# A hybrid decoder step: the MLP's up projection in 16 pairs of seven block products, the norm factor on the down units, the single-token state behind the delta rule

## The edit

The up projection takes its units in 16 pairs. In a pair the weights of two row tiles by two column tiles form a 2x2 block matrix (four such pairs of row tiles are summed), and the tokens are halved (260 and 260) so that the activations form one too. The product of the two is made of seven block products instead of eight (the Winograd form of Strassen's scheme): four sums of weight blocks for each pair, four sums of activation blocks made once, and sums of the results. A block product is 12 matmuls of 260 columns, so a pair has 84 matmuls in place of 96. The four weight sums of a pair are made by GpSimd (`weight_sums`), which also makes three of the four sets of activation sums and, in three groups of four, the additions of the down units to `ht`. The partial results are kept by ScalarE from PSUM in `tp` and added by VectorE. A pair's weights land in one of two buffers `wp` (1 MB each); split weights have three slots. The last block product of a pair (`late_block`) runs in the next pair, or, for the fourth of a group, within the first down unit. The loops are written out.

The factor `rb` is no longer multiplied into u but into each down unit's sum (`td`), since it is constant along the channels. Its reciprocal is cut in four parts, one in each of the first four pairs.

The single tokens' state update is made in four quarters, in tiles that lie elsewhere: the first two are loaded before the last value pages, and the work runs behind the delta rule, beside the last gates and the merge units.

```diff
+F_A11, F_A12, F_A22, F_S1, F_S2, F_S3, F_S4 = range(7)
+B_11, B_T1, B_T2, B_22, B_21, B_T3, B_T4 = range(7)
+BIG_CHUNKS, CHUNKS_M = 20, 24
...
-        state = at("state", [P, NS * HA, DA], F32, r2)
-        dbc = at("dbc", [P, DA, NS * HA], F32, r2 + 16640)
+        state = at("state", [P, 2, 8, DA], F32, r1 + 33280)
+        dbc = at("dbc", [P, 2, DA, 8], F32, r1 + 41472)
...
-        rel = at("rel", [P, 2, NT], F32, r1 + 39520)
-        uu = at("uu", [P, 2, NT], F32, r1 + 43680)
+        xf_h = at("xf_h", [P, 4, 7, HALF_T], F32R, split_at + 16384)
+        xf_l = at("xf_l", [P, 4, 7, HALF_T], F32R, r1 + 33280)
+        w2_h = at("w2_h", [P, KT, P], F32R, r2)
+        w2_l = at("w2_l", [P, KT, P], F32R, r2 + 4096)
+        t4_h = [at("t4_h0", [P, 4, P], F32R, r2 + 8192), at("t4_h1", [P, 4, P], F32R, ht_at - 4160)]
+        t4_l = [at("t4_l0", [P, 4, P], F32R, r2 + 10240), at("t4_l1", [P, 4, P], F32R, ht_at - 2112)]
+        xt = at("xt", [P, 2, 7, HALF_T], F32, r2 + 12288)
+        rel = at("rel", [P, 2, 4, HALF_T], F32, r2 + 12288)
+        td = at("td", [P, 2, NT], F32, r2 + 20608)
+        tp = at("tp", [P, 2, 3, HALF_T], F32, r2 + 26848)
+        sqh = at("sqh", [P, 2, NT], F32, r2 + 26848)
+        ssum = at("ssum", [P, NT], F32, ht_at + KT * NT * 4 + 1024)
+        wp = [at("wp0", [P, 7, 4, P], F32, r1 + 62400), at("wp1", [P, 7, 4, P], F32, 16512)]
...
+            block_order += [("p1_done", m), ("p5_done", m)] + [("p4_done", m - 1)] * (m % 4 > 0)
+            block_order += [("p6_done", m), ("p3_done", m), ("p2_done", m), ("p7_done", m)] + [("p4_done", m)] * (m % 4 == 3)
...
+        def pair_high(act, m, s):
+            raw = pair_raw(m)
+            act.wait_ge(S["t_out"], 4 * m + (2, 3, 1, 4)[s])
+            if s < 3:
+                slot_free(act, big_of(m, s))
+                act.activation(high_slot(big_of(m, s)), raw[:, 2 * s:2 * s + 2].rearrange("p b i c -> p (b i) c"),
+                               ACT.Copy).then_inc(S_hi, 1)
+            else:
+                if m >= 2:
+                    act.wait_ge(*late("block_done", block_at("p4_done", m - 1)))
+                act.activation(t4_h[m % 2][:], raw[:, B_T4], ACT.Copy).then_inc(S_hi, 1)
+        def pair_low(dve, m, s):
+            raw = pair_raw(m)
+            dve.wait_ge(S_hi, U_MLP + chunk_of(m, s) + 1)
+            if s < 3:
+                f = big_of(m, s)
+                dve.tensor_tensor(low_slot(f), raw[:, 2 * s:2 * s + 2].rearrange("p b i c -> p (b i) c"),
+                                  high_slot(f).bitcast(F32), ALU.subtract).then_inc(S_lo, 1)
+            else:
+                dve.tensor_tensor(t4_l[m % 2][:], raw[:, B_T4], t4_h[m % 2][:].bitcast(F32), ALU.subtract).then_inc(S_lo, 1)
...
+                if b == 7:
+                    sp.wait_ge(S["s_out"], NCH)
                     sp.wait_ge(qb_kept, 32)
-                    sp.dma_start(state[:], state_delta[0].rearrange("b h d e -> d (b h) e")).then_inc(st_landed, 16)
-                    sp.dma_start(dbc[:].rearrange("p e n -> p (e n)"),
-                                 bc(qb_dram.rearrange("(o b) c -> o (b c)", o=1), [P, NS * WB])).then_inc(st_landed, 16)
+                    load_state(0)
+                    load_state(1)
...
+                if u - U_MERGE in (1, 3):
+                    q = (u - U_MERGE) // 2
+                    store_state(q)
+                    sp.wait_ge(sd_stored, 16 + 16 * q + 16)
+                    load_state(q + 2)
...
+                if i < 4:
+                    up = w_up[0].rearrange("(i t p) c -> t p i c", t=2, p=P)
+                    col = (4 * g + i) * 2 * P
+                    for blk, t, c in ((B_11, 0, col), (B_T1, 0, col + P), (B_22, 1, col + P), (B_21, 1, col)):
+                        sp.dma_start(wp[n % 2][:, blk], up[t, :, :, c:c + P]).then_inc(wp_landed[n % 2], 16)
...
+            def weight_sums(m, first=0, last=4):
+                if first == 0:
+                    n = 8 * (m // 4) + m % 4
+                    g.wait_ge(wp_landed[n % 2], 16 + 64 * (n // 2 + 1))
+                raw = pair_raw(m)
+                for i, (out, a, b) in enumerate(((B_T3, B_22, B_T1), (B_T1, B_T1, B_11), (B_T2, B_22, B_T1), (B_T4, B_21, B_T2))):
+                    if first <= i < last:
+                        if i >= 2:
+                            g.wait_ge(S["t_out"], 4 * m + i)
+                        g.tensor_tensor(raw[:, out], raw[:, a], raw[:, b], ALU.subtract).then_inc(S["t_out"], 1)
+            for i in range(3):
+                g.wait_ge(*late("x_scaled", 2 * i + 2))
+                f = xt[:, i % 2]
+                g.tensor_tensor(f[:, F_S3], f[:, F_A11], f[:, F_S1], ALU.subtract)
+                link(g.tensor_tensor(f[:, F_S1], f[:, F_S1], f[:, F_A22], ALU.add))
+                link(g.tensor_tensor(f[:, F_S2], f[:, F_S1], f[:, F_A11], ALU.subtract))
+                g.tensor_tensor(f[:, F_S4], f[:, F_A12], f[:, F_S2], ALU.subtract).then_inc(S["forms_added"], 1)
+                if i == 1:
+                    weight_sums(0)
+            for m in range(PAIRS):
+                if m % 4:
+                    weight_sums(m)
+                if m % 4 < 3 or m == PAIRS - 1:
+                    continue
+                for d in range(8 * (m // 4), 8 * (m // 4) + 8):
+                    g.wait_ge(*late("ts_out", d + 1))
+                    g.tensor_tensor(ht[:, d % 8], ht[:, d % 8], td[:, d % 2], ALU.add).then_inc(S["h_out"], 1)
+                    if d % 8 == 5:
+                        weight_sums(m + 1, 0, 2)
+                    if d % 8 == 6:
+                        weight_sums(m + 1, 2, 4)
...
-            def mlp(g, last=False):
-                for i in range(16):
-                    if 1 <= i <= 8:
-                        act.wait_ge(S["uu_ready"], g * 8 + i)
-                        A(mh[:, i - 1], uu[:, (i - 1) % 2], ACT.Copy).then_inc(S["uh_out"], 1)
-                    if not (last and i >= 14):
-                        split_high(act, U_MLP + i + 2, g * 16)
-                    if i < 8:
-                        act.wait_ge(unit_done, g * 16 + (U_MLP + i + 1))
-                        A(rel[:, i % 2], unit_ps((U_MLP + i) % 2), ACT.Relu).then_inc(S["rel_out"], 1)
-                        act.wait_ge(S["rel_out"], g * 8 + (i + 1))
-                        A(rel[:, i % 2], rel[:, i % 2], ACT.Square).then_inc(S["relsq_out"], 1)
...
+                i, odd = divmod(j, 2)
+                if j < 6:
+                    split_high(act, U_OUT + j + 2)
+                else:
+                    pair_high(act, 0, j - 6)
+                if j < 7:
+                    square(j, j + 1)
+                else:
+                    act.wait_ge(S["h_out"], 8)
+                if i >= 2 and not odd:
+                    act.wait_ge(*late("forms_l", 2 * i - 2))
+                A(xt[:, i % 2, 1:3] if odd else xt[:, i % 2, 0:4:3], ht[:, j].rearrange("p (a c) -> p a c", a=2), ACT.Copy,
+                  scale=fw[:, R_N2 + j:R_N2 + j + 1]).then_inc(S["x_scaled"], 1)
+                if odd:
+                    act.wait_ge(*late("x_scaled", j + 1))
+                    forms_high(i, 0, 3)
+                elif i:
+                    forms_b(i - 1)
+            square(7, 8)
+            forms_b(3)
...
+            def kept_sums(m, slot, src, after):
+                act.wait_ge(*late("block_done", block_at(after, m + 1)))
+                if m == 0:
+                    act.wait_ge(S["ssum_ready"], 8)
+                if m >= 2:
+                    act.wait_ge(S["sqa_out"], m - 1)
+                A(tp[:, m % 2, slot], src, ACT.Copy).then_inc(S["kept_out"], 1)
+            def late_squares(m):
+                act.wait_ge(*late("block_done", block_at("p4_done", m + 1)))
+                A(rel[:, m % 2, 2], x_bank(m), ACT.Relu).then_inc(S["c21_out"], 1)
+                act.wait_ge(*late("c21_out", m + 1))
+                act.wait_ge(S["rel_out"], m + 1)
+                A(rel[:, m % 2, 2:4], rel[:, m % 2, 2:4], ACT.Square).then_inc(S["relsq_out"], 1)
...
+            for m in range(PAIRS):
+                g, r = divmod(m, 4)
+                if m == 0:
+                    pair_high(act, 0, 2)
+                kept_sums(m, 0, x_bank(m), "p1_done")
+                pair_high(act, m, 3)
+                kept_sums(m, 2, z_bank, "p5_done")
+                if r < 3:
+                    pair_high(act, m + 1, 0)
+                else:
+                    down_high(act, 8 * g)
+                if r:
+                    late_squares(m - 1)
+                    u_high(m - 1, 0)
+                kept_sums(m, 1, x_bank(m), "p6_done")
+                if r:
+                    u_high(m - 1, 1)
+                if r < 3:
+                    pair_high(act, m + 1, 1)
+                else:
+                    down_high(act, 8 * g + 1)
+                act.wait_ge(*late("c_out", c_at("c22_out", m + 1)))
+                if m >= 2:
+                    act.wait_ge(S["ul_out"], 2 * m - 2)
```

(203 more changed lines are left out.)

238 lines of the change are left out of this document (148 added, 90 removed).

## What the kernel has to compute

```python
def merge_and_mlp(x, y_a, y_b, gate_a, gate_b, w_out, norm2_w, w_up, w_down):
    mixed = jax.nn.sigmoid(gate_a) * y_a + jax.nn.sigmoid(gate_b) * y_b
    h = x + mixed @ w_out
    u = jnp.square(jax.nn.relu(rmsnorm(h, norm2_w) @ w_up))
    return h + u @ w_down

def gated_delta_recurrent(q, k, v, g, beta, s0):      # the 8 single tokens
    def step(state, xs):
        qt, kt, vt, gt, bt = xs
        state = state * jnp.exp(gt)[..., None, None]
        kv = jnp.einsum('bhd,bhde->bhe', kt, state)
        state = state + kt[..., :, None] * ((vt - kv) * bt[..., None])[..., None, :]
        return state, jnp.einsum('bhd,bhde->bhe', qt, state)
```

## The kernel as it stood

| | |
|---|---|
| time, median of 3 (lowest to highest) | 960.09 us (959.72 to 961.59) |
| the profiled execution: its span, the only time recorded of it | 958.9 us |
| mean granted TensorE clock | 0.993 |
| TensorE matmul busy (PE) | 931.3 us, 97% |
| VectorE (DVE), ScalarE (ACT), GpSimd (POOL) busy | 514.8, 400.1, 237.0 us |
| the chain that ended last: PE, DVE, ACT, POOL | 89%, 4%, 2%, 2% |
| of it the matmul line of all units, L462 | 72% |
| HBM read, written | 146.51 MB, 8.95 MB |

### Its profile

The page is one execution under the profiler, slowest core; times in us unless marked ns, Lnnn a source line. Parts: engine busy times, 40 slices in busy tenths (PEclk is TensorE's granted clock), DMA queues, the critical chain, the costliest instruction groups (busy, mean ns, idle before and its releaser), DMA issues.

```text
span 958.9 us, 21255 instructions
## 1 busy us (share of the span) xinstructions
PE 931.3 (97%) x8658; PEld 877.0 (91%) x8658; DVE 514.8 (54%) x716; ACT 400.1 (42%) x694; POOL 237.0 (25%) x140
## 2 busy tenths in 40 slices
PE   6999999999997998999999999999999999999997
PEld 6999999998986776678899999999999999999997
DVE  5237598988887644332256657743443344334444
ACT  7435545556753455422222334422442145124433
POOL 2006975667779002000000004570000000000000
PEclk9999999999997999999999999999999999999999
DMA  8666696676686388679634942323333332253312
GB/s 251 175 229 209 206 305 191 194 221 194 202 261 195 100 253 275 217 239 294 198 89 133 284 119 82 107 79 102 89 88 89 98 98 88 88 150 113 94 37 89
DMA packets 184173, 156.50 MB, mean 163 GB/s; under 512 B 9217, under 2 KB 146123, under 8 KB 183702
## 3 DMA queue, kind: packets, MB, share of 16 engines
q1 hardware_dynamic: 165126, 141.33, 48.0%
q10 hardware_dynamic: 18968, 14.07, 4.8%
HBM read 146.51 MB, written 8.95 MB: 162 GB/s over the span
## 4 chain that ended last, share of the span: by engine, by line
PE 89%; DVE 4%; ACT 2%; POOL 2%; DMA 1%; issue 1%; SPq 1%; ACTq 0%; DVEq 0%
PE ps L462 72%; PE ps L2152 3%; PE ps L2161 3%; PE ps L2004 2%; PE ps L1823 2%; POOL ring L775 1%; PE ps L1971 1%; PE ps L2174 1%; PE ps L1994 1%; PE ps L2228 1%; DMA w_raw<-in_w_in 1%; PE ps L2181 1%; DVE lg L1277 1%; PE ps L1861 1%; DVE w_low L451 1%
## 5 line engine op out<-in xcount | busy, mean ns | idle before, releaser
L462 PE MATMUL ps<-xh,w_high 128*128 128x256 f32 x1216 | 256.8, 292 | 1.3 <-DVE w_low L451 0.9
L462 PE MATMUL ps<-xl,w_high 128*128 128x256 f32 x1216 | 245.4, 283 | 0.0
L462 PE MATMUL ps<-xh,w_low 128*128 128x256 f32 x1216 | 245.2, 283 | 0.0
L451 DVE TENSOR_TENSOR w_low<-w_raw,w_high 128x1024 fp32r<-128x1024 f32 x123 | 161.4, 1312 | 149.9 <-ACT w_high L446 149.6
L446 ACT ACTIVATE w_high<-w_raw 128x1024 fp32r<-128x1024 f32 x124 | 131.2, 1058 | 260.2 <-PE ps L462 258.8
L462 PEld LDWEIGHTS ps<-xh,w_high 128*128 128x128 f32 x1216 | 187.8, 189 | 17.9 <-issue 13.0
L462 PEld LDWEIGHTS ps<-xh,w_low 128*128 128x128 f32 x1216 | 189.1, 189 | 0.0
L462 PEld LDWEIGHTS ps<-xl,w_high 128*128 128x128 f32 x1216 | 189.0, 189 | 0.0
L775 POOL TENSOR_TENSOR ring<-ring,qb 128x1024 f32<-128x1024 f32 x64 | 153.0, 2414 | 109.0 <-DVE mtqk L1292 52.1
L462 PE MATMUL ps<-ml,w_high 128*128 128x256 f32 (+1 forms) x640 | 128.9, 283 | 0.0
L462 PE MATMUL ps<-mh,w_low 128*128 128x256 f32 (+1 forms) x640 | 128.9, 283 | 0.0
(11 more groups left out here) (378 smaller groups left out, 1117.6 us busy)
## 6 DMA issues: line engine op xcount, KB each, us to landing
ring<-in_cache_k SPq DMA_DIRECT2D x128, 256.0 KB, 3.2
ring<-in_cache_v SPq DMA_DIRECT2D x128, 256.0 KB, 3.5
w_raw<-in_w_in SPq DMA_DIRECT2D x66, 256.0 KB, 4.1
w_raw<-in_w_up SPq DMA_DIRECT2D x64, 256.0 KB, 3.1
w_raw<-in_w_down SPq DMA_DIRECT2D x64, 256.0 KB, 2.9
w_raw<-in_w_in ACTq DMA_DIRECT2D x24, 256.0 KB, 4.3
w_raw<-in_w_out SPq DMA_DIRECT2D x16, 256.0 KB, 3.3
ht_dram<-ht ACTq DMA_DIRECT2D x1, 2080.0 KB, 15.0
```

The lines of the kernel that those rows point to most:

```text
L451: dve.tensor_tensor(w_low[:, u % 2], w_raw[:, u % 4], w_high[:, u % 2].bitcast(F32), ALU.subtract).then_inc(S_lo, 1)
L462: last = pe.matmul(out[:, a:b], w[:, u % 2, k, :], x[:, i, a:b], start=(first + i == 0 and w is w_high and x is rhs_h), stop=(first + i == ...
```

## On the chip

The kernel now needs 1.1% more time.

The kernel after takes 970.58 us (median of 4, 969.06 to 972.13) against 960.38 us before: a ratio of 1.0106, interval 1.0089 to 1.0122. It is slower by 10 us where 950 us was forecast. The profiled execution took 972.13 us, its span is 970.3 us.

A forecast was written before the change was run, and what follows sets the result against it. The prediction took TensorE to bound the kernel in the MLP and summed 960 - 23 (fewer matmuls) + 4.5 (entry) + 4 (turns) + 4 (waits in pairs) + 0.8 (end) = 950 us, 8 times in 10 within 942 to 962 us.

The forecast's parts named there:

- 192 matmuls fewer are worth 23 us, all on the path: MLP pairs: removing 16 x 12 = 192 matmuls of 0.1198 us each saves 23 us; a pair lasts 10.1 instead of 11.5.
- Moving the state costs nothing that can be sized: Single tokens' state update in its new place: costs or gives nothing that could be sized, so no term in the sum.
- 4 us of waits inside the pairs: Inside MLP pairs: VectorE needs about 8 of 10.1 us and GpSimd's operations slow it; 4 us allowed for waits.
- 4.5 us at the entry: MLP entry: last h tile must become sums before two blocks end; 6.5 us, some 2 covered, 4.5 us lost.
- 1 us at each of four turns from up to down: Turns from up to down: work after the late block has only 24 matmuls (2.9 us) as cover; 4 us in all.
- 0.8 us at the end: End of the kernel: one more VectorE product, costing 0.8 us.
- The strongest way to the other side: Twelve pairs: VectorE and GpSimd exclude each other, period 13.7 us, 43 us over, giving 989 us; no chance of its own.
- 0.14 for slower: Whole kernel: the chance given to a slower result, beside 0.80 for faster and 0.06 for within 0.2%.

## Review

### Why the forecast of 950 us was wrong

The kernel after takes 970.6 us against 960.4, where 950 was forecast with a range of 942 to 962. The main cause is the work given to GpSimd, at places where VectorE has little slack: an operation of GpSimd and one of VectorE that reads two SBUF tiles don't run beside one another, so both are stretched, and TensorE waits for what comes of them. With the 24 operations of the state's update cut to 2 of 128 columns, and all else left, the kernel took 963.1 us, 7.4 less; with the weight sums of 14 of the 16 pairs cut to 8 columns of one row tile it took 959.1 us, 11.5 less. The first is most of the loss of 10.2 us, the second more than all of it. The two were not tried together; added up they would give 951.7 us, an estimate that no run shows.

The terms of the forecast add up to 9.7 us less than before; the profiled execution came out 11.4 us longer (970.3 against 958.9 us), 21.1 us away. By steps, as judged below, that is 9.6 us ahead of the MLP, 6.4 more inside the pairs, 4.1 more at the entry, 1.2 less at the turns, and some 2 that no wait explains.

- **192 matmuls fewer are worth 23 us, all on the path.** Right. 2,880 matmuls at the spacing of before (370.1 us / 3,072 = 0.1205 us) are 347.0 us; the MLP takes 371.1. So the gain is there and 24.1 us of waits and slower matmuls eat it.
- **Moving the state costs nothing that can be sized.** This is the step that failed most. The update was moved from the first MLP units, where it had stretched VectorE (low split 1738 ns, a product 1795 instead of 700) without one wait of TensorE, to the end of the gates, where nine operations of VectorE of 0.2 us stand right ahead of the first merge unit. Six of them took 1.0 to 1.5 us, ending with one of GpSimd's; TensorE waited 5.9 us, restarted at half its clock, and the MLP began 9.6 us late. The state's move alone, in the kernel before, cost 8.0 us (968.4). Held back until that chain was through, the time was the same by other waits (970.1 us): four, 5.2 us in all, for the merge units' weights. The needed row was at hand: a stretched VectorE had been read as free because TensorE didn't wait, but that held only for the place where it stood.
- **4 us of waits inside the pairs.** Mechanism right, size wrong. Six waits of 1.3 to 2.3 us and a fall of the clock behind one cost 10.4 us. They come in the first pair of a group, where the second pair's sums stand behind GpSimd's addition to `ht` (2.2 us), and in the third, where the fourth pair's weights land late (GpSimd waits 4.9 us for them), since their load starts only when the buffer is free. From there the chain is two sums of GpSimd (3.0 and 3.8 us), a high part (1.06 us) and either the copy behind it or the low part (1.3 and 1.7 us). Changing the order in ScalarE's and VectorE's queues moved the waits to the low part and gave nothing (971.0 us). With the sums made small the waits were gone, and the MLP took 360.5 us instead of 371.1.
- **4.5 us at the entry.** Mis-sized, 8.6 us: TensorE stood still for 5.4 us, and with the slower matmuls behind it the second pair began 17.8 us after the first, where its 76 matmuls need 9.2. Three sums on VectorE, taken as 1.2 us, took 3.8 us beside GpSimd's weight sums; the fourth, alone, took 0.42 us. Filling the wait with other matmuls kept the clock up and saved 0.9 us there, nothing in the total (970.6 us).
- **1 us at each of four turns from up to down.** Wrong. The chain from the group's last block product through relu, square, roundings and low part is covered every time, but for 0.2 us once. There is one wait of 2.8 us, at the first turn alone, which ends just when the last quarter of the reciprocal ends (637.62 us beside TensorE's restart at 637.72; the same 0.1 us in the traces of all five other runs with the new MLP). It is TensorE's wait for `inv_ready` by its place; no run took it away.
- **0.8 us at the end.** Right: 12.9 us against 12.1.
- **The strongest way to the other side**, VectorE and GpSimd shutting each other out until a pair's period is theirs, 989 us: this did happen, but at 10.4 us and not 43. It was given 0.14 for slower, too little. Its sum took each of twelve periods by itself, 1.45 us for a sum of GpSimd where one alone takes 1.3, and VectorE's additions from PSUM, which GpSimd doesn't hold up. By an estimate over the four pairs of a group, VectorE is busy for 30 us with small sums, less 5 us of additions from PSUM, and twelve sums of 1.3 us come to 16 us: 41 us, just what the 336 matmuls of the four pairs take without a wait (40.5 us). So the pairs are full, not far over. The stretched duration of one engine contains the other's turn, so durations read while both run may not be added.

Of the MLP's 24.1 us the entry, the waits inside the pairs and the wait at the first turn explain 21.8; about 2.3 us aren't assigned to any wait.

### What to carry to other kernels

Work moved to GpSimd is not free because GpSimd is idle: where VectorE has operations that read two SBUF tiles, ask what waits for each of them, and count the undisturbed durations of both as one engine's. A chain of tiny VectorE operations is a costly place for it: here six of 0.2 us each paid for a GpSimd operation, 6.4 us in all. When a wait of TensorE names a copy or a split, reorder nothing before asking what the engine in front of it was waiting for.

### What the runs showed of the hardware

- VectorE's operations that read two SBUF tiles and GpSimd's take turns, each for a whole instruction: 64x32 operations of 0.2 us took 0.96 to 1.54 us beside GpSimd's 128x512. A copy of one SBUF tile of 128x32 was stretched as well (1.46 us against 0.18). Operations of VectorE that read PSUM and one SBUF tile were not (696 and 696 ns), nor were ScalarE's (its rounding of 128x1024 takes 1.05 us with and without). A reduction that reads a single SBUF tile was not either: of 64 in the kernel after, 58 stand for more than half of their time beside an operation of GpSimd, and all 64 take 1.20 to 1.23 us. The Trainium skill names operations with two SBUF inputs and fp32 copies within SBUF on the page "SBUF — State Buffer", section "SBUF: two separate sides"; these runs agree.
- The recorded duration contains the time locked out: GpSimd's 128x512 sums are recorded at 1.3 us alone and up to 2.4 us beside VectorE.
- After waits of 5.3 and 5.9 us the granted clock was 0.5 for 6.8 us each time, beginning while TensorE still stood; after one of 2.3 us, 0.5 for 3.4 us. It doesn't come out alike each time: behind the wait of 2.8 us at the first turn the clock stayed at 1.0 in the kernel after and was 0.5 for 3.4 us in the traces of all five variants of it, and with the small sums it was 0.5 for 3.4 us, not 6.8, behind the entry's wait of 5.4 us. What that costs depends on what comes next: 2.1 us in the merge units, where nothing else waited (94.4 us against 92.2), and 0.9 us at the MLP's entry.
